# Key and value page loads of a decode attention stage: two key buffers instead of three, and other places in the issue order

**Profile.** One profiled execution on the slowest core, in us unless ns is written; L12 is line 12 of the kernel. 1 busy time (PEld: TensorE's weight loads), 2 busy tenths in 40 slices (PEclk: granted clock), 3 DMA queues, 4 the chain that ended last, 5 costly groups with the idle time before them and its releaser, 6 DMA issues. The chain is left out here.

```text
span 2832.2 us, 52395 instructions
## 1 busy us (share of the span) xinstructions
PE 2516.2 (89%) x21869; PEld 1821.9 (64%) x21869; DVE 1467.7 (52%) x2995; ACT 554.3 (20%) x1170; POOL 92.6 (3%) x133
## 2 busy tenths in 40 slices
PE   6989999877877887878678887999999999999998
PEld 4566666545555555556355555778888888888886
DVE  3349999951551642722545555665643443543543
ACT  3221000021222212312344443211200100100101
POOL 0010000000000100100101110000000000000000
PEclk8989999988898897887799999999999999999999
DMA  5414222141220322311657674531111111111111
GB/s 166 116 30 156 74 66 76 62 152 34 81 85 23 91 64 65 84 43 25 211 195 220 205 238 146 181 122 30 45 45 31 44 45 45 32 43 45 45 30 71
DMA packets 289077, 252.38 MB, mean 89 GB/s; under 512 B 53527, under 2 KB 240505, under 8 KB 288718
## 3 DMA queue, kind: packets, MB, share of 16 engines
q1 hardware_dynamic: 208502, 187.67, 22.0%
q10 hardware_dynamic: 80344, 61.41, 7.4%
HBM read 200.43 MB, written 48.59 MB: 88 GB/s over the span
## 5 line engine op out<-in xcount | busy, mean ns | idle before, releaser
L502 PE MATMUL first_banks<-hT,w_pr 128*128 128x384 f32 (+3 forms) x1392 | 442.4, 479 | 4.1 <-PEq L178 4.1
L502 PEld LDWEIGHTS first_banks<-hT,w_pr 128*128 128x128 f32 (+1 forms) x1392 | 264.3, 191 | 175.4 <-issue 22.9
L989 PE MATMUL rwkv_banks<-h_chunk,w_gate 128*128 128x384 f32 (+1 forms) x768 | 300.2, 537 | 28.1 <-ACT gate_rows L1326 13.3
L2436 DVE TENSOR_TENSOR x<-x,ps_mm 128x272 f32<-128x272 f32 x280 | 121.0, 436 | 308.0 <-PE ps_mm L2403 307.8
L989 PEld LDWEIGHTS rwkv_banks<-h_chunk,w_gate 128*128 128x128 f32 x768 | 156.8, 215 | 123.6 <-issue 56.2
L2403 PE MATMUL ps_mm<-merged_then_hidden,w_mm 128*128 128x272 f32 x960 | 227.1, 393 | 1.6 <-DVE sums_of_right_sides L2656 0.9
L2403 PEld LDWEIGHTS ps_mm<-merged_then_hidden,w_mm 128*128 128x128 f32 x960 | 182.2, 190 | 39.9 <-DVE sums_of_right_sides L2656 1.3
L2403 PE MATMUL ps_mm<-v_T_and_gates_then_h_mlp,w_mm 128*128 128x272 f32 x864 | 204.5, 392 | 0.0
L2427 ACT COPY merged_then_hidden<-ps_mm 128x272 f32<-128x272 f32 x160 | 61.5, 385 | 722.0 <-PE ps_mm L2403 722.0
L2403 PEld LDWEIGHTS ps_mm<-v_T_and_gates_then_h_mlp,w_mm 128*128 128x128 f32 x864 | 164.1, 190 | 33.9
L751 DVE TENSOR_SCALAR_CACHE_REDUCE idx_pages<-scores,mid 128x384 f32<-128x384 f32 (+1 forms) x180 | 170.2, 946 | 6.4
(11 more groups left out here) (443 smaller groups left out, 3694.2 us busy)
## 6 DMA issues: line engine op xcount, KB each, us to landing
k_pages<-in_cache_k SPq DMA_DIRECT2D x128, 256.0 KB, 3.6
v_pages<-in_cache_v SPq DMA_DIRECT2D x128, 256.0 KB, 4.1
w_gate<-in_w_in ACTq DMA_DIRECT2D x48, 512.0 KB, 4.1
w_mm<-in_w_mlp_in SPq DMA_DIRECT2D x32, 512.0 KB, 4.8
w_mm<-in_w_mlp_out SPq DMA_DIRECT2D x32, 512.0 KB, 5.0
w_pr<-in_w_in SPq DMA_DIRECT2D x27, 512.0 KB, 6.1
proj_T<-stage_pr ACTq DMA_DIRECT2D x24, 548.0 KB, 5.6
v_T_and_gates_then_h_mlp<-gates_T SPq DMA_DIRECT2D x16, 544.0 KB, 4.8
```

Of the source, the lines that this page charges most:

```text
L502: ins = MM(B[0:width, 6 + q % 2, 0:m], wk[:, k, 0:width], p.hT[:, k, t0:t0 + m], start=(k == 0), stop=(k == KO - 1))
L989: ins = MM(B[:, GB, 0:w], gw[:, n % 2, k, :], hc[:, k, 0:w], start=(k == 0), stop=(k == KO - 1))
L2436: self.nc.vector.tensor_tensor(to, to, ps, ALU.add).then_inc(self.by_dve, 1)
```

**Timings so far.**

| what | value |
|---|---|
| median of 3 runs | 2833.96 us (2832.0 to 2836.17) |
| the profiled execution | 2833.96 us |
| its span in the profile | 2832.2 us |
| TensorE busy over the span | 2516.2 us (89%) |
| VectorE, ScalarE busy over the span | 1467.7 us (52%), 554.3 us (20%) |
| `attention` in the trace | about 1361 to 1760 us |

**Computes.**

```python
k_sel = jnp.where(from_past, cache_k[phys, slot], _gather_rows(k, new_sel).astype(cache_k.dtype))
v_sel = jnp.where(from_past, cache_v[phys, slot], _gather_rows(v, new_sel).astype(cache_v.dtype))
...
logits = jnp.einsum('bthd,btkhd->bthk', q, k_sel).astype(jnp.float32) * ATT_SCALE
logits = logits + jnp.moveaxis(bias, -1, -2)
logits = jnp.where(valid[:, :, None, :], logits, -jnp.inf)
probs = jax.nn.softmax(logits, axis=-1)
return jnp.einsum('bthk,btkhd->bthd', probs.astype(v_sel.dtype), v_sel)
```

**Patch.**

`k_pages` gets two slots instead of three, with two semaphores `k_in`. A group of keys is now loaded when group J - 2 has been turned, and its key in SyncE's list is b + 0.2 j - 0.18 instead of b + 0.2 j - 0.38. The four groups of values of a batch get the keys b + 0.37 + 0.01 j (batch 0: 0.65 + 0.01 j) instead of b + 0.40 + 0.2 j. TensorE's side only follows the new slot numbers.

```diff
-    kp, vp = sb("k_pages", [128, 3, QP, HA * DH]), sb("v_pages", [128, NPG, HA * DH])
+    kp, vp = sb("k_pages", [128, 2, QP, HA * DH]), sb("v_pages", [128, NPG, HA * DH])
...
-    k_in = [p.sem(f"at_k_in{j}") for j in range(3)]
+    k_in = [p.sem(f"at_k_in{j}") for j in range(2)]
...
             def keys():
                 for J in range(NB * NQ):
                     b, j = divmod(J, NQ)
-                    yield b + 0.2 * j - 0.38
-                    if J >= 3:
-                        sp.wait_ge(S["k_turned"], (J - 2) * HP)
+                    yield b + 0.2 * j - 0.18
+                    if J >= 2:
+                        sp.wait_ge(S["k_turned"], (J - 1) * HP)
                     for g in range(QP):
                         n = b * NPG + j * QP + g
                         pages[n] = sp.value_load(ids[0:1, n:n + 1], min_val=0, max_val=cache_k.shape[0] - 1)
-                        sp.dma_start(kp[:, J % 3, g, :],
+                        sp.dma_start(kp[:, J % 2, g, :],
                                      cache_k[ds(pages[n], 1), :, :, :].rearrange("a p h d -> (a p) (h d)"))\
-                            .then_inc(k_in[J % 3], 16)
+                            .then_inc(k_in[J % 2], 16)
...
             def values():
                 for b in range(NB):
                     for j in range(NQ):
-                        yield b + 0.40 + 0.2 * j
+                        yield b + 0.37 + 0.01 * j if b else 0.65 + 0.01 * j
                         if b:
                             sp.wait_ge(S["v_used"], (b - 1) * NQ + j + 1)
...
                 if c == 0:
-                    pe.wait_ge(k_in[J % 3], (J // 3 + 1) * 16 * QP)
+                    pe.wait_ge(k_in[J % 2], (J // 2 + 1) * 16 * QP)
...
-                    ins = nc.tensor.transpose(KT[:, c % 2, g * 128:g * 128 + 128], kp[:, J % 3, g, c * 128:c * 128 + 128],
+                    ins = nc.tensor.transpose(KT[:, c % 2, g * 128:g * 128 + 128], kp[:, J % 2, g, c * 128:c * 128 + 128],
                                               p.ident[:, :])
```

**Predicted.** The prediction took TensorE's one fixed order in the attention stage to bound the kernel. Its terms, 42.3 + 1 - 3 - 11 = +29.3, were written as +30 us, or 2864 us, with a range of 2840 to 2888.

**After the run.** New time over old: 1.0165, so slower.

The change makes the kernel slower: 2878.06 us (median of 4 runs, 2874.58 to 2880.41) against 2832.98 us of the kernel before, a ratio of 1.0165 with a 95% interval of 1.0136 to 1.0195, or +45 us. In a second set of runs on another chip the ratio was 1.0182 (1.0143 to 1.022). Forecast were +30 us and 2840 to 2888. The side and the range held; the size was a third too small.

What follows compares the result with a forecast made beforehand.

Steps and rivals of the forecast that it cites:

- K(b,3) late in seven batches: In attention, each batch's last key group, issued behind sixteen value pages, makes TensorE wait in batches 1 to 7: 42.3 us.
- T: Time from a batch's first value page issue until its last key group can be used; 19.0 us forecast per batch.
- The second read of the page numbers of K(b,3): On SyncE, the last key group reads its page numbers again after the values did: 0.77 + 3.62 less 0.34, 4.05 us.
- issuing and carrying end close together: For the 20 pages of values and last key group: data alone takes 15.6 us, about what the sum allows.
- rival C: Issue on SyncE is quicker than said and data is the limit: +12 us, 2846; chance 0.17.
- What a wait costs beyond itself: Behind each TensorE wait: 1.1 us a batch lost to the lower clock, 1.5 off for catching up; together -3 us.
- K(b,1) behind the mask: On SyncE's queue, the second key group is now issued behind the mask and lands slightly late: +1 us.
- The gains: Earlier att_v and att_k: 4 us at the start, 4.2 plus 1 at head pair 1, 1.8 at head pair 2; 11 us.
- A: Rival: the pages land in time and only the gains stay, so faster, 2823 us; chance 0.08.
- B: Rival: the waits come but the attention stage swallows them, 4.5 of each 6 us absorbed: about 0, 2834; chance 0.08.
- D: Rival: the clock takes its full price, crowding too: +57 us, 2891; chance 0.12.
- the crowding: Half a microsecond of crowding in the page transfers, with a landing of 4.6, gives waits of 52.8 us in all.

Runs made afterwards that it cites:

- one_read: The changed kernel, but from batch 1 on the last key group reuses the page registers the values had read; 1.0155 of the kernel before.
- before_again: The kernel before, unchanged, run once more for a second trace; one run, 2817.4 us.
- changed_again: The changed kernel, unchanged, run once more on another chip; 1.0182 of the kernel before.
- k3_first: The changed kernel, but with each batch's last key group issued ahead of its sixteen value pages, two key buffers kept; 0.9977 of the kernel before.
- half_values: The changed kernel, but from batch 1 on each value page is loaded with half its channels, reads as changed; one run, 2867.27 us.

**Why the prediction was right in its direction and short in its size.**

- **K(b,3) late in seven batches, 42.3 us.** T grew by 41.0 us and the waits are 40.2. T was 17.9 to 18.7 us where 19.0 was forecast, and 23.6 where 22.2 was. Its parts were off in a small way: the sixteen value pages took 11.2 us on average instead of 11.3, landing 3.2 instead of 3.6. The row of the one burst of before carried this term.
- **The second read of the page numbers of K(b,3).** It is there, and it costs SyncE what was said. It does not cost the kernel that, as one_read shows: without it the data is the limit, 0.3 us a batch sooner. The forecast's remark that issuing and carrying end close together was right; rival C, in which cheaper issue would give +12 us, was not open, since the data would not have let it: with the cheaper issue T was 17.4 to 19.4 us outside batch 2, not 16.6.
- **What a wait costs beyond itself, -3 us: this is the term that failed.** Measured +10.1 us (post). I took 1.1 us a batch for the clock and 1.5 off for work that the other engines catch up. The seven stretches post summed (length, then busy time per engine), for before, before_again, the changed kernel and changed_again:

```profile
sum 129.15, PE 94.09 PEld 57.27 DVE 71.35 ACT 52.79 POOL 12.40; mean PE 13.44 PEld 8.18 DVE 10.19 ACT 7.54 POOL 1.77
...
sum 131.54, PE 97.22 PEld 59.47 DVE 71.39 ACT 53.32 POOL 12.44; mean PE 13.89 PEld 8.50 DVE 10.20 ACT 7.62 POOL 1.78
...
sum 140.66, PE 109.18 PEld 67.37 DVE 67.44 ACT 51.35 POOL 9.98; mean PE 15.60 PEld 9.62 DVE 9.63 ACT 7.34 POOL 1.43
...
sum 140.31, PE 108.26 PEld 67.17 DVE 67.60 ACT 51.39 POOL 9.95; mean PE 15.47 PEld 9.60 DVE 9.66 ACT 7.34 POOL 1.42
```

  For the same work, but for some two small matmuls a batch that now fall outside, TensorE is busy 13.1 us longer, 1.9 a batch, where the forecast had 1.1 (2.2 behind the first wait, 4.85 less 2.63). The granted clock of these stretches was 0.80 to 1.00 before and is 0.67 to 0.90 in the changed kernel. Its idle time in them has shrunk by 2.9 us, 0.4 a batch, where the forecast had 1.5. So the clock was put 5.4 us too low and the catching up 7.6 us too high. Behind the first wait the short waits on ScalarE stand nearly as before (0.60, 0.77 and 0.77 us there, 0.41, 0.77 and 0.77 here). By the code they are mostly the time in which TensorE may not refill `turn_ps` until ScalarE has copied it out, which is no backlog that a pause could clear; no experiment tests that reading.
- **K(b,1) behind the mask, +1.** The waits were 0.25 and 1.59 us, and pre of the five batches 1, 3, 5, 6 and 7 grew by 2.0 us in all: right in kind, a microsecond short.
- **The gains, -11.** Ahead of batch 1 they were 6.7 in these two traces (forecast 4), but 3.2 by all eight of the same order, so the surplus is luck. At head pair 1, pre of batch 2, 2.7 us instead of 5.2: att_k did leave earlier, but 6.2 us behind the mask's start and not the 5.4 I had, since the first read of K(2,1), 0.77, was forgotten, and it took 4.8 us until TensorE had it (5.0 before). At head pair 2, 0.5 instead of 1.8. In all 9.9, or 6.4 with the 3.2.
- **The rivals.** A (in time, faster) and B (swallowed) did not come. The Trainium skill, "Trainium Kernel Development and Optimization" (Best Practices), asks to double-buffer so that DMA overlaps with compute; k3_first agrees, with two buffers and 1.7 us of waits for keys from 1380 on. What decided in the changed kernel was how late the second buffer is refilled. Of D, the clock came to 13.1 of the 15 us of its full price, and 10.1 net; the crowding did not come.

Sum of the stage: 41.0 + 2.0 (late pages) + 10.1 - 9.9 (gains) = 43.2, where the forecast had 42.3 + 1 - 3 - 11 = 29.3. Of the 13.9 us between them, 13.1 are the clock and the catching up; late pages and gains differ by 0.3 and 1.1. That the gains come so near their 11 is partly the luck told above.

**What to carry to other kernels.**

In a fixed issue order a load is as late as everything that is written ahead of it, and the price of a place can be read from the trace: the time from the release of the queue's head to the need, against the issue time of all that goes first. Here a buffer could be given up where the load that refills it stood in front of the bulk transfers, and not behind them. Each of the seven waits, 2.5 to 9.3 us long, cost 1.4 us on top in the mean, and the short latencies elsewhere absorbed at most 0.4 us of it. And compare a stage over several traces that share its order: the first trace of the changed kernel flattered its start by 5 us.

**What the runs showed of the hardware.**

Issuing can be as scarce as bandwidth. Single issues within the first value burst of the changed kernel:

```profile
1417.93 0.38 SPq L1848 DMA_DIRECT2D v_pages<-in_cache_v  x1
1418.41 0.38 SPq L1848 DMA_DIRECT2D v_pages<-in_cache_v  x1
...
1420.31 1.47 SPq L1848 DMA_DIRECT2D v_pages<-in_cache_v  x1
1421.87 0.39 SPq L1848 DMA_DIRECT2D v_pages<-in_cache_v  x1
...
1424.93 0.34 SPq L1848 DMA_DIRECT2D v_pages<-in_cache_v  x1
1426.03 0.34 SPq L1848 DMA_DIRECT2D v_pages<-in_cache_v  x1
```

With the page number in a register one issue follows the other after 0.48 us, with a read of the number in between after 1.10: the read costs 0.62 us. The Trainium skill, "DMA: Bandwidth & Descriptors" (Latency and other measured facts), gives a floor of about 600 ns for a `tensor_load`; the trace agrees if the register instructions up to the next issue are counted in, while its TENSOR_LOAD record alone is 0.27 us (median). One issue in the burst took 1.47 us, and one at the same place takes 1.29 us in half_values, so half the bytes do not take it away. Nearly every burst has one or two such issues, at places from the second to the twelfth; what makes them wait was not found. The Trainium skill, the same page (Issuing engines are not separate DMA queues), calls the sequencer's time usually small relative to the DMA; here, for 20 transfers of 256 KB, the issuing took 15.5 of the 18.4 us to the need of K(1,3), and half the bytes did not shorten T.
